# Moving VectorE's Strassen sums into the gaps of attention and mLSTM in a one-core layer kernel

## The diff under test

The same sums are formed by the same instructions, at other points of VectorE's program. The four sums of q 8 stand between `mix_b(0)` and `attn_normalise(1, 256)`; those of the memory's input ("hm") stand in `head_out(1)`, between the mean square and the wait for GpSimd's root; 9S1, 9S3 and 9S2 stand after `head_out(1)`, before `mix_b(1)`; 9S4 and the four of q 10 after it. Only the sums of "mix" stay between the first products, two of them ahead of `take_out(8, 1)`. Since attention's matrix Z is still in use at these points, the homes of q 8 and 11 and those of q 10 and 12 change places (T_f against Z_f). The helper functions are moved up without a change.

```diff
 ORDER_OF_SUMS = """
-    hmT1 hmT3 hmT2 hmT4    8S1 8S3 8S2 8S4    9S1 9S3 9S2 9S4    mixT1 mixT3 mixT2 mixT4    10S1 10S3 10S2 10S4
+    8S1 8S3 8S2 8S4    hmT1 hmT3 hmT2 hmT4    9S1 9S3 9S2 9S4    10S1 10S3 10S2 10S4    mixT1 mixT3 mixT2 mixT4
     11S1 11S3 11S2    12S1 12S3 12S2 12S4    11S4    crossT1 crossT3 crossT2 crossT4    13S1 13S3 13S2 13S4""".split()
...
-        homes = {8: (Z_f[:, 1024:2048], Z_f[:, 0:1024], hvo_f[:, 2048:3072]),
+        homes = {8: (T_f[:, 1024:2048], T_f[:, 0:1024], hvo_f[:, 2048:3072]),
                  9: (u_f[:, 0:1024], u_f[:, 1024:2048], hvo_f[:, 3072:4096]),
-                 10: (T_f[:, 1024:2048], T_f[:, 0:1024], qkv_f[:, 0:1024]),
-                 11: (Z_f[:, 1024:2048], Z_f[:, 0:1024], hvo_f[:, 3072:4096]),
-                 12: (T_f[:, 0:1024], qkv_f[:, 1024:2048], T_f[:, 1024:2048]),
+                 10: (Z_f[:, 1024:2048], Z_f[:, 0:1024], qkv_f[:, 0:1024]),
+                 11: (T_f[:, 1024:2048], T_f[:, 0:1024], hvo_f[:, 3072:4096]),
+                 12: (Z_f[:, 0:1024], qkv_f[:, 1024:2048], Z_f[:, 1024:2048]),
...
                 did(V.tensor_scalar(hms[:, h4], hss[:, h4], 1.0 / DB, EPS, ALU.mult, ALU.add), s_mean)
+                if t:
+                    sum_T_of("hm", hmT, 1, 3, 2, 4)
                 dve.wait_ge(s_root, 4 + t)
...
             mix_b(0)
+            sum_S_of(8, 1, 3, 2, 4)
             attn_normalise(1, 256)
             head_out(1, 2)
+            sum_S_of(9, 1, 3, 2)
             mix_b(1)
+            sum_S_of(9, 4)
+            sum_S_of(10, 1, 3, 2, 4)
...
-            sum_T_of("hm", hmT, 1, 3, 2, 4)
-            sum_S_of(8, 1, 3, 2, 4)
-            sum_S_of(9, 1, 3, 2, 4)
+            dve.wait_ge(s_mixA, 2)
+            sum_T_of("mix", hT, 1, 3)
             take_out(8, 1)
-            dve.wait_ge(s_mixA, 2)
-            sum_T_of("mix", hT, 1, 3, 2, 4)
-            take_out(8, 2)
-            take_out(8, 6)
-            sum_S_of(10, 1, 3)
-            take_out(8, 5)
-            sum_S_of(10, 2, 4)
+            sum_T_of("mix", hT, 2, 4)
+            for i in (2, 6, 5):
+                take_out(8, i)
             for i in (1, 2):
                 for q in (9, 10):
                     take_out(q, i)
```

More of the change, by code:

```diff
@@ L1825, in _, with summed, sum_S_of, sum_T_of @@
             did(V.tensor_tensor(vb[:, 0, :, :], vb[:, 0, :, :], over(w0, DB1), ALU.mult), s_vw)
+            sums_done = []
+            def summed(name, out_, a, b_, op):
+                assert ORDER_OF_SUMS[len(sums_done)] == name
+                sums_done.append(name)
+                did(V.tensor_tensor(out_, a, b_, op), s_sums)
+                settle()
+            def sum_S_of(q, *which):
+                dve.wait_ge(s_ring[q % RING], 16 * (q // RING + 1))
+                for i in which:
+                    a, b_, op = {1: (quarter_of(q, 1, 0), quarter_of(q, 1, 1), ALU.add),
+                                 3: (quarter_of(q, 0, 0), quarter_of(q, 1, 0), ALU.subtract),
+                                 2: (sum_S(q, 1), quarter_of(q, 0, 0), ALU.subtract),
+                                 4: (quarter_of(q, 0, 1), sum_S(q, 2), ALU.subtract)}[i]
+                    summed(f"{q}S{i}", sum_S(q, i), a, b_, op)
+            def sum_T_of(name, x_, *which):
+                def part(k, t):
+                    return x_[:, 4 * k:4 * k + 4, t * P:(t + 1) * P]
+                for i in which:
+                    a, b_ = {1: (part(0, 1), part(0, 0)), 3: (part(1, 1), part(0, 1)),
+                             2: (part(1, 1), sum_T(name, 1)), 4: (sum_T(name, 2), part(1, 0))}[i]
+                    summed(f"{name}T{i}", sum_T(name, i), a, b_, ALU.subtract)
             def head_out(t, sig_done):
```

## The computation

```python
h = rmsnorm(x, norm_mix)
qa, ka, va, qb, kb, vb, ob, ib, fb = split(h @ w_in)
out_a = swa_sink_attention(qa, ka, va, sinks, rel_bias)      # window attention, 8 heads
hb = mlstm_chunkwise(silu(conv(qb)), silu(conv(kb)), vb, ib, log_sigmoid(fb))   # 2 chunks of 128
hb = headwise_rmsnorm(sigmoid(ob) * hb) * mlstm_norm
mix = concatenate([out_a, hb])
x = x + mix @ w_out                                          # products 9 and 10
hc, hm = rmsnorm(x, norm_cross), rmsnorm(mem, norm_mem)
cq, ck, cv = hc @ w_cq, hm @ w_ck, hm @ w_cv                 # 11 and 12; ck plain; 8 and 13
x = x + (softmax(cq @ ck.T / 16) @ cv) @ w_co
hz = rmsnorm(x, norm_moe)
for e in range(32):                                          # top 2 of one group per token
    y += comb[:, e] * ((silu(hz @ w_gate[e]) * (hz @ w_up[e])) @ w_down[e])
out = rmsnorm(x + y, norm_final)
```

## The kernel as it stood

| what | value |
|---|---|
| median of 3 runs | 719.98 us |
| the profiled execution, its own time | 720.24 us |
| its span in the profile | 718.5 us |
| PE busy | 589.0 us, 82% |
| DVE busy | 206.1 us, 29% |
| ACT busy | 89.8 us, 12% |
| chain that ended last | PE 56%, DMA 35%, DVE 4% |

### Profiler output for the unedited kernel

How to read it: one execution, slowest core, us unless ns; L and a number is a source line. 1 busy time by engine, 2 the same in 40 slices (tenths; PEclk the granted TensorE clock), 3 DMA queues, 4 the chain that set the end, 5 groups by cost and what they waited for, 6 DMA issues and landing times.

```text
span 718.5 us, 8819 instructions
## 1 busy us (share of the span) xinstructions
PE 589.0 (82%) x3703; PEld 350.4 (49%) x3703; DVE 206.1 (29%) x513; ACT 89.8 (12%) x200; POOL 7.6 (1%) x19
## 2 busy tenths in 40 slices
PE   6999999989999999996865948659477594785975
PEld 5875568878998575441422414224143241332421
DVE  2367354788643133211202102012010110101101
ACT  2122213101012031100100001000010000100012
POOL 0000000000000000000000000000000000000000
PEclk9999999999999999998979879789797897978998
DMA  9998252400854968999999999999999999999991
GB/s 316 386 373 223 74 184 69 157 30 1 314 224 164 431 244 323 428 427 426 428 430 424 429 427 429 427 427 428 428 425 430 428 424 428 430 428 421 423 368 67
DMA packets 39787, 239.59 MB, mean 333 GB/s; under 512 B 4815, under 2 KB 7236, under 8 KB 26820
## 3 DMA queue, kind: packets, MB, share of 16 engines
q1 hardware_dynamic: 38316, 237.51, 81.2%
q10 hardware_dynamic: 1432, 1.51, 1.0%
HBM read 237.76 MB, written 1.25 MB: 333 GB/s over the span
## 4 chain that ended last, share of the span: by engine, by line
PE 56%; DMA 35%; DVE 4%; SPq 3%; issue 1%; ACT 0%; POOL 0%; POOLq 0%; DVEq 0%; ACTq 0%
DMA ring<-in_w_exp_up_dram 21%; PE bank L708 9%; DMA arena<-in_w_exp_up_dram 9%; PE bank L1330 8%; PE bank L1316 7%; PE bank L1544 5%; PE bank L689 4%; DMA arena<-in_w_exp_down_dram 4%; PE bank L744 4%; PE bank L766 4%; SPq L464 3%; PE bank L1540 3%; PE bank L1304 2%; PE bank L1390 2%; DVE arena L1893 2%
## 5 line engine op out<-in xcount | busy, mean ns | idle before, releaser
L708 PE MATMUL bank<-ring,arena 128*32 128x512 f32 x608 | 138.7, 695 | 52.3 <-DMA arena<-in_w_exp_up_dram 34.9
L708 PE MATMUL bank<-arena 128*32 128x512 f32 x416 | 121.7, 713 | 52.0 <-DMA ring<-in_w_exp_up_dram 37.3
L1002 DVE TENSOR_TENSOR arena<-bank,arena 128x256 f32<-128x256 f32 x32 | 13.6, 425 | 309.1 <-PE bank L689 309.1
L708 PEld LDWEIGHTS bank<-ring,arena 128*32 128x32 f32 x608 | 34.6, 126 | 98.0 <-issue 98.0
L708 PEld LDWEIGHTS bank<-arena 128*32 128x32 f32 x416 | 29.8, 129 | 104.7 <-issue 102.2
L689 PEld LDWEIGHTS bank<-arena 128*128 128x128 f32 x512 | 58.5, 192 | 14.1 <-issue 13.4
L689 PE MATMUL bank<-arena 128*128 128x64 f32 x512 | 61.0, 277 | 0.0
L744 PE MATMUL bank<-arena 128*128 128x512 f32 x128 | 58.1, 595 | 1.3 <-ACT arena L625 1.3
L1316 PE MATMUL bank<-arena,ring 128*128 128x256 f32 x256 | 56.5, 379 | 0.0
L1330 PE MATMUL bank<-ring,arena 128*128 128x512 f32 (+2 forms) x144 | 56.4, 546 | 0.0
L1316 PEld LDWEIGHTS bank<-arena,ring 128*128 128x128 f32 x256 | 48.2, 190 | 7.4 <-issue 1.1
(11 more groups left out here) (229 smaller groups left out, 534.1 us busy)
## 6 DMA issues: line engine op xcount, KB each, us to landing
ring<-in_w_exp_up_dram SPq DMA_DIRECT2D x17, 2048.0 KB, 38.3
ring<-in_w_exp_gate_dram SPq DMA_DIRECT2D x15, 2048.0 KB, 34.8
arena<-in_w_exp_gate_dram SPq DMA_DIRECT2D x13, 2048.0 KB, 35.0
ring<-in_w_exp_down_dram SPq DMA_DIRECT2D x13, 2048.0 KB, 31.3
arena<-in_w_exp_down_dram SPq DMA_DIRECT2D x13, 2048.0 KB, 29.9
arena<-in_w_exp_up_dram SPq DMA_DIRECT2D x12, 2048.0 KB, 38.2
ring<-in_w_in_dram SPq DMA_DIRECT2D x5, 2048.0 KB, 14.8
arena<-in_w_exp_down_dram SPq DMA_DIRECT2D x7, 1024.0 KB, 24.9
```

The source lines that it names most:

```text
L708: mm = nc.tensor.matmul(bank[6][32 * j:32 * j + 32, :], xe[:, k, SLOTS * e:SLOTS * (e + 1)], w[j][:, (k % 4) * 512:(k % 4 + 1) * 512], sta ...
```

## Measured

The kernel needs nearly the same time, 0.47% less.

The changed kernel takes 715.12 us (median of 10 runs, 713.04 to 716.56) against 718.75 us for the kernel before in the same comparison (median of 10, 715.81 to 720.37). The ratio is 0.9953, with a 95% interval of 0.9937 to 0.9970, so it is faster by 3.4 us (2.2 to 4.5); the two medians themselves lie 3.6 us apart. The profiled executions differ by more: 720.24 against 714.90 us, spans of 718.5 and 713.1 us.

The account below looks back on a forecast made before the run. TensorE was taken to bound the kernel where the change acts, except for one wait on VectorE. Wait 2.0, low clock 1.7 and small waits 0.4 sum to 4.1 us, giving 715.9 us, range 714.9 to 717.8.

Parts of the forecast that it names:

- second price: In the 5.6 us after TensorE's wait at 145.4 us, granted clock averages 0.70, losing 1.7 us; the change removes this.
- That the wait goes, and that no new one arises: TensorE's 1.97 us wait at 143.4 to 145.4 us vanishes, as VectorE's take_out of 8P1 ends at 142.4.
- The second head output: Four memory sums need 2.9 us in VectorE's 1.12 us gap; output 1.8 us later, at 128.6, before TensorE's transposes at 130.5.
- a wait can merely move: Rival: delayed transposes or first products move idle time and low clock elsewhere, 720.5 us; chances 0.07 within 0.2%, 0.03 slower.
- The small waits: TensorE's waits of 0.2 and 0.3 us between later products vanish, VectorE being some 7 us lighter; counted as 0.4 us.
- That all of it reaches the end: After the products, TensorE runs nearly without waits to 312 us; the experts' weight stream moves forward whole, keeping all 4.1 us.

## Looking back

### Why the prediction was right, with two terms mis-sized

The prediction was 715.9 us, 4.1 us below the kernel before; the changed kernel takes 715.12 us against 718.75 in the same comparison, 3.4 us less by the ratio of 0.9953 (0.9937 to 0.9970).

**The main cause.** VectorE formed twelve sums between its last step for mLSTM and the copy of the first product's bank, and TensorE idled 1.97 us for that copy before the third product. The changed kernel forms eight of these sums earlier, mostly in time in which VectorE was idle, and the copy is ready 0.8 us before TensorE wants it. With these eight sums alone moved, and all others left where they were, the kernel took 715.5 us against 719.15, the ratio of the full change (0.9953). With a wait of some 2 us put back into the changed kernel by four needless operations on VectorE, and nothing else, two sets of ten runs gave the time of the kernel before again (ratios of 1.0002 and 0.9997). The idle time had a second price, a low granted clock behind it in a share of the executions, which went with it.

**That the wait goes, and that no new one arises** was right step by step. The prediction had VectorE's end of the copy 1.0 us ahead of TensorE; the trace has 0.8. The second head output was delayed as forecast and still came before TensorE's transposes: they run at 129.06 to 130.53 us, the output ends at 128.1. That a wait can merely move is real, though: with only the copy put ahead of four of the sums, TensorE waited 2.72 us at a product six places further on, the low clock followed it there, and the time was 1.0024 of before (1.0002 to 1.0045). What kept the change from that are two gaps of VectorE, 8.0 us while ScalarE takes attention's exponentials and 1.1 us while GpSimd forms a root; the four sums at the root need 1.8 us more than that gap, and that delay reached nothing.

**The second price of the wait** was counted in full, 1.7 us. The mechanism is right and the size of one occurrence too: with a wait of 2.05 us put back by the four operations, the stretch of products, from the first of them to the transposes of x, took 36.13 us when the granted clock fell behind it (to 0.56 to 0.59 of full speed over 2 us, mostly the level of 1.2 GHz) and 34.45 us in another execution of the same kernel, with a wait of 2.06 us, in which it stayed at 2.4 GHz. Between 108 and 312 us no profile of any kernel here has a lower clock than 1.00 in another place than at such a wait. That it comes in every execution was wrong, and this term is the first that was mis-sized. Of 30 runs of the kernel before, 8 took 716.0 to 717.7 us, with a mean granted clock of 0.922 or 0.923, and 22 took 718.5 us or more, 20 of them with at most 0.920. If the two groups are the executions without and with it, which only the profiled ones show directly, it costs 1.68 x 22/30 = 1.2 us in the mean, an estimate. The groups' means are 2.5 us apart, though, so that something else goes with it, and what that is stays open. The Trainium skill, "TensorE: Matmul & The Clock Gate", section "What's actually happening", says that the array's clock passes at half or full rate according to how busy the engine has been of late. Four profiles agree: the clock was at 1.00 in the work before each wait and low behind 1.97, 2.05, 2.72 and 4.95 us. In two others it stayed at 1.00 behind 1.33 and 2.06 us.

**The small waits** of 0.2 and 0.3 us between later products were to go, since VectorE had less to do; 0.4 us of the sum (the two make 0.5). They didn't: 0.20 and 0.31 us after, as before. This is the second mis-sized term, nothing instead of 0.4, and the step that failed is that a lighter engine makes every wait on it shorter. The change took nothing off VectorE just ahead of these waits. Before the first it idles 1.30 us ahead of each of five take-outs, and then forms two sums for a later weight (153.91 to 156.40 us) just when the bank of one product (9P6) has to be read, so that the next product into it (9P7) starts late at 157.00. Before the second it works without a pause from 159.07 to 167.3 us, on sums of later weights, squares and take-outs that the change left as they were.

**That all of it reaches the end** was right. The wait for the experts' weights begins at 307.85 us instead of 312.17, and the last of their loads ends 4.50 us earlier, with the transfer rate unchanged at some 427 GB/s. The stream starts when TensorE's progress frees its places, and so moves as a whole: from the end of the stretch of products to the end of the last load it took 516.2 to 517.1 us in eight profiled executions, whose stretches took from 32.16 to 39.04 us.

Put together: 2.2 us for the wait (the 3.89 us between the stretches of the two profiles less the 1.68 of the low clock), 1.2 us for the share of executions with the low clock and nothing for the small waits give 3.4 us, as measured. The interval of 2.2 to 4.5 us holds 4.1 us too, so the traces show the two misses and the time alone doesn't. The stretch is 3.89 us shorter in the two profiles because the one of before had the low clock. The spans of the profiles differ by 5.4 us, since 0.4 us were there from the start and 0.9 us lie behind the last load, where the eight profiled executions differ by 2.4 us among themselves.

Luck has a part in how near 715.9 us came. It was worked out from 719.98 us, the median of three runs that all lie in the slower group; ten runs gave 718.75. From there the forecast of 4.1 us would have led to 714.65 us, just outside the stated range.

Not settled is what decides whether the low clock comes behind a wait of some 2 us; the length of the wait alone doesn't. Between the products it came in two of three profiled executions with a wait of 1.97 to 2.06 us, not behind 1.33 us, and behind 2.72 and 4.95 us. At the last load of the experts TensorE waited too, and there it came behind 2.25 us in one execution but not behind 1.29 to 2.84 us in the seven others.

### What to carry to other kernels

Work that TensorE will wait for is best placed where its operands are there already and its engine idles for something else; the eight sums here, 7.9 us of work, went beside 9 us of such gaps at no cost, and moving more of them gained nothing. Before moving a single instruction ahead, follow the engine's queue to the next place where it is waited for: if the engine is busy all the way, the wait only moves. Price a TensorE wait of some microseconds at its own length plus, in a share of the executions, what a low clock behind it costs (1.7 us here), and look at the single times for two groups rather than at one profile.

### What was not expected of the hardware

- The same kernel, with the same wait of 2.05 or 2.06 us, was followed by a granted clock of 0.59 and 0.56 in two stretches of 2 us in one execution and by 1.00 in another; this alone makes 1.68 us between executions.
- GpSimd's root of 128x4 took 1.38 us beside VectorE's sums, in six profiled executions, and 1.01 us beside an idle VectorE, in two. It cost nothing, as the sums lasted longer. The Trainium skill, "SBUF — State Buffer", section "Who interferes with whom", says that a VectorE instruction with two inputs in SBUF contends with a GpSimd instruction that reads SBUF; the durations agree with it, but no run here tried it by itself.
- Behind the last load of the experts, seven of eight profiled executions have 3.35 to 3.63 us without a matmul and the low clock after it, in which the next 32 matmuls take 4.2 to 5.4 us; behind 2.33 us, in the eighth, they took 2.79 us at 1.00.
- TensorE's idle time was 0.2 us less than what a wait cost: the stretch grew by 2.28 us with 2.06 us of wait, and by 1.55 us with 1.33.
